# Reordering the first three steps of a two-layer attention kernel: products earlier, x tiles asked for sooner, one table load

**Profiler page.** The page is one execution under the profiler, slowest core; times in us unless marked ns, Lnnn a source line. Parts: engine busy times, 40 slices in busy tenths (PEclk is TensorE's granted clock), DMA queues, the critical chain, the costliest instruction groups (busy, mean ns, idle before and its releaser), DMA issues. The chain is left out here.

```text
span 755.8 us, 11398 instructions; the slowest of 8 cores (614.1 to 758.0 us)
## 1 busy us (share of the span) xinstructions
PE 705.7 (93%) x3777; PEld 568.6 (75%) x3777; DVE 397.2 (53%) x978; ACT 327.9 (43%) x922; POOL 229.4 (30%) x481
## 2 busy tenths in 40 slices
PE   2899999999999999999999999898999969899974
PEld 2667878887878878878877887687888845588863
DVE  2577756756756756756756656755323222333311
ACT  3565544544545535535544544643222213344430
POOL 0345444434444444444444444311111122000000
PEclk9999999999999999999999999999999979999998
DMA  6942112111111121111112113256110089300010
GB/s 184 273 164 67 43 36 56 42 47 51 45 50 50 43 53 49 43 52 51 43 39 63 43 35 96 73 169 206 58 56 29 30 287 375 114 1 1 0 57 30
DMA packets 48776, 60.54 MB, mean 80 GB/s; under 512 B 5568, under 2 KB 30912, under 8 KB 48704
## 3 DMA queue, kind: packets, MB, share of 16 engines
q1 hardware_dynamic: 48416, 59.16, 25.2%
q10 hardware_dynamic: 288, 0.52, 0.2%
HBM read 53.74 MB, written 5.93 MB: 79 GB/s over the span
## 5 line engine op out<-in xcount | busy, mean ns | idle before, releaser
L111 PE MATMUL core_a_pj<-core_wide_h,core_a_store 128*128 128x512 f32 x504 | 210.7, 418 | 13.9 <-DVE core_wide_l L1265 13.9
L113 PE MATMUL core_a_pj<-core_wide_h,core_a_store 128*128 128x512 f32 x504 | 201.1, 399 | 0.0
L112 PE MATMUL core_a_pj<-core_wide_l,core_a_store 128*128 128x512 f32 x504 | 200.6, 398 | 0.0
L111 PEld LDWEIGHTS core_a_pj<-core_wide_h,core_a_store 128*128 128x128 f32 x504 | 96.4, 191 | 31.1 <-DVE core_a_store L1273 13.8
L113 PEld LDWEIGHTS core_a_pj<-core_wide_h,core_a_store 128*128 128x128 f32 x504 | 96.1, 191 | 22.8
L112 PEld LDWEIGHTS core_a_pj<-core_wide_l,core_a_store 128*128 128x128 f32 x504 | 96.7, 192 | 17.5
L1177 ACT ACTIVATE core_a_p<-core_a_sc,core_a_nmax 128x128 f32<-128x128 f32 (+6 forms) x112 | 76.9, 687 | 69.7 <-DVE core_a_nmax L1461 66.4
L1573 POOL TENSOR_TENSOR core_a_roped<-core_a_xcos,core_a_xsin 128x128 f32<-128x128 f32 x112 | 76.2, 699 | 99.9 <-DVE core_a_xsin L1517 99.9
L1163 ACT ACTIVATE core_a_aT<-core_a_tr 128x512 f32<-128x512 f32 (+2 forms) x80 | 37.5, 469 | 149.3 <-PE core_a_tr L726 149.3
L1461 DVE TENSOR_REDUCE core_a_nmax<-core_a_sc 128x1 f32<-128x128 f32 (+6 forms) x112 | 77.5, 692 | 3.8
L741 PE MATMUL core_a_o<-core_a_v,core_a_aT 128*128 128x128 f32 x448 | 62.5, 283 | 0.6 <-DVE core_a_og L1498 0.5
(11 more groups left out here) (185 smaller groups left out, 1108.2 us busy)
## 6 DMA issues: line engine op xcount, KB each, us to landing
raw<-in_w_in_a SPq DMA_DIRECT2D x62, 256.0 KB, 2.8
raw<-in_w_out_a SPq DMA_DIRECT2D x16, 256.0 KB, 3.3
core_own_w<-in_w_b SPq DMA_DIRECT2D x16, 256.0 KB, 7.3
core_w_out_b<-in_w_out_b SPq DMA_DIRECT2D x2, 2048.0 KB, 19.9
core_oin<-in_x SPq DMA_DIRECT2D x7, 512.0 KB, 6.6
scratch_o<-core_a_og SPq DMA_DIRECT2D x56, 64.0 KB, 1.5
core_oin<-scratch_o SPq DMA_DIRECT2D x7, 512.0 KB, 4.8
core_a_p<-in_x SPq DMA_DIRECT2D x7, 512.0 KB, 4.3
```

The lines of the kernel that those rows point to most:

```text
L111: pe.matmul(out, stat[0], mov[0], start=first, stop=False)
L112: pe.matmul(out, stat[0], mov[1], start=False, stop=False)
L113: return pe.matmul(out, stat[1], mov[0], start=False, stop=last)
```

**Timings so far.**

- time, median of 3: 763.43 us
- the profiled execution's own time: 760.25 us
- spans of cores 0 to 3: 614.1, 668.5, 753.0, 755.8 us
- spans of cores 4 to 7: 758.0, 754.3, 757.0, 755.7 us
- TensorE busy on the core of the page: 705.7 us, 93% of its span of 755.8 us
- core 4, 20 to 30 us: TensorE busy, granted clock, DMA share: 7.19 us, 0.96, 0.95
- core 4, 30 to 40 us: 9.79 us, 0.87, 0.88
- core 4, 40 to 50 us: 8.06 us, 0.83, 0.43
- core 4, 50 to 60 us: 10.00 us, 1.00, 0.48

**Task.**

```python
h = _rmsnorm(x, norm_a[l])
q, k, v, g = jnp.split(h @ w_in_a[l], [A_QK, 2 * A_QK, 2 * A_QK + A_WIDTH], axis=-1)
q = _rope(q.reshape(b, s, 2 * A_HEADS, A_HEAD_DIM), pos)
k = _rope(k.reshape(b, s, 2 * A_HEADS, A_HEAD_DIM), pos)
...
s = jnp.einsum('bqhd,bkhd->bhqk', q, k, preferred_element_type=jnp.float32) * (A_HEAD_DIM ** -0.5)
p = _masked_softmax(s, q_pos, k_pos).reshape(b, A_HEADS, 2, sq, -1)
a = p[:, :, 0] - lam * p[:, :, 1]
return jnp.einsum('bhqk,bkhe->bqhe', a.astype(v.dtype), v)
...
o = _rmsnorm(o, subln_a[l]) * (1.0 - lam_init)
o = o.reshape(b, s, A_WIDTH) * jax.nn.silu(g)
x = x + o @ w_out_a[l]
```

**Patch.** TensorE does the rest of tile 1's products in step 1 ahead of the first turn, then four items of tile 2 ahead of the first scores; step 2 goes on with tile 2 from its fifth item. x tile 2 is asked for in the prologue, and later ones one step sooner; its split moves ahead of step 1 on ScalarE and into step 0 on VectorE. The tables of cos and sin of tiles 1 and on come in one load. The gains and masks are prepared in step 1, and the row factors and the scaling of the rotation one step later.

```diff
@@ SyncE
-                for p, t in enumerate(role.tiles[1:], 1):
-                    sp.dma_start(cs[:, p, :], dram["cs"][:, t * 96:(t + 1) * 96]).then_inc(cs_loaded, 16)
+                if late:
+                    load_xT(2)
+                t = role.tiles[1]
+                sp.dma_start(cs[:, 1:N, :], dram["cs"][:, t * 96:(t + N - 1) * 96].rearrange("p (t n) -> p t n", n=96)).then_inc(cs_loaded, 16)
...
             def step(c, proj, mid, old, tail):
+                if late and c + 3 < N:
+                    load_xT(c + 3)
                 if c + 2 < N:
-                    load_xT(c + 2)
                     load_xin(c + 2)
@@ TensorE
                 elif c == 1:
-                    first = 4
+                    project(1, range(4, KC))
+                    first = KC
+                elif late and c == 2:
+                    project(2, range(4, 6))
+                    first = 6
...
-                if proj:
+                if proj and first < cut:
                     project(c, range(first, cut))
+                if late and c == 1:
+                    wait(pe, proj_free, 1)
+                    project(2, range(0, 4))
...
-                if proj and cut < KC:
+                if proj and first <= cut < KC:
                     project(c, range(cut, KC))
@@ ScalarE
+                    if c == 1:
+                        act.wait_ge(lam_step, 2)
+                        for j in range(2):
+                            act.activation(lams[:, 2 + j:3 + j], lams[:, j:j + 1], ACT.Exp).then_inc(lam_exp, 1)
                     if fill and c == STEPS:
                         hi("o", 0, 0)
                     else:
                         queries_keys(m)
                 if late and c == 1:
-                    split_x(2)
                     square_x(2)
...
-                if c == 0:
-                    act.wait_ge(lam_step, 2)
-                    for j in range(2):
-                        act.activation(lams[:, 2 + j:3 + j], lams[:, j:j + 1], ACT.Exp).then_inc(lam_exp, 1)
...
                 if late and c == 1:
+                    split_x(3)
                     prepare(c, proj)
-                    split_x(3)
...
-                if n == KC - 1:
-                    square_x(1)
+            if late:
+                split_x(2)
+            square_x(1)
             run_steps(step)
@@ VectorE
-                    dve.wait_ge(cs_loaded, 16 * (N - 1))
+                    dve.wait_ge(cs_loaded, 16)
...
-                    else:
+                    elif c > 1:
                         queries_keys(m)
...
                     dve.scalar_tensor_tensor(out=gated, in0=gtanh, scalar=1.0, in1=pj[:, m % 2, 384:512],
                                              op0=ALU.add, op1=ALU.mult).then_inc(proj_free, 1)
+                    if c == 1:
+                        prepare_gains()
+                        prepare_masks()
+                        queries_keys(m)
...
-                if late and c == 1:
-                    split_x(2)
+                if 1 <= c < N:
+                    scale_rotation(c)
                 if proj:
...
-                if c == 0:
-                    prepare_constants()
+                if late and c == 0:
+                    split_x(2)
+                if c == 1:
+                    finish_gains()
...
-                if c + 1 < N:
-                    scale_rotation(c + 1)
@@ GpSimd
-                if c + 1 < N:
-                    token_factor(c + 1)
+                if 1 <= c < N:
+                    token_factor(c)
```

More of the change, by code:

```diff
@@ L1292, in prepare_gains, with finish_gains @@
                 dve.tensor_reduce(lams[:, 0:2], lamp.rearrange("p (a n) -> p a n", a=2), AX.X, ALU.add).then_inc(lam_step, 1)
+            def finish_gains():
                 dve.wait_ge(lam_exp, 2)
@@ L1298, in prepare_gains, with prepare_masks @@
                 dve.tensor_scalar(sub, sub, 0.5 * (1.0 - LAM_INIT), None, ALU.mult).then_inc(setup, 1)
-            def prepare_constants():
-                prepare_gains()
+            def prepare_masks():
                 dve.wait_ge(masks_loaded, 48 if role.shared else 32)
```

**Estimate beforehand.** TensorE, busy without a break from about 50 us, was taken as the bound, so early gains would stand. Tile 1's keys 0.8 us sooner, with the clock counted unchanged, led to 762.6 us, range 760.2 to 764.4.

**Outcome.** New time over old: 1.0215, so slower.

The changed kernel takes 780.57 us (780.42 to 781.66) against 764.51 us of the kernel before: a ratio of 1.0215, with an interval of 1.0198 to 1.0232. It is slower by 16 to 17 us; 762.6 us had been forecast, in a range that ended at 764.4.

A forecast was written before the change was run, and what follows sets the result against it.

The forecast's parts named there:

- the first stop: TensorE's 2.80 us stop before the first turn of queries and keys, to be filled with twelve products of tile 1.
- 0.8 us sooner: Keys of tile 1, which the transpose of tile 0's probabilities awaits: forecast near 40.7 us instead of 41.51.
- 1.9 had been counted: VectorE's last maximum of tile 0: forecast at about 34.0 instead of 35.9 us, from splitting x tile 2 early.
- 6.7 had been counted: Chain on VectorE and ScalarE from tile 0's last maximum to tile 1's keys: forecast to take 6.7 us.
- 5.65 + 0.75 - 0.3: Maximum to keys before, 5.65 us; plus VectorE's weight item no longer hidden, 0.75; less a scaling leaving the chain, about 0.3.
- the slower case: TensorE's long stop holds the clock at 1.2 GHz through scores and most next products: 1.7 us more lost, about 764.4 us.
- nothing is removed: The change only puts twelve products of tile 1 into TensorE's first stop and twelve of tile 2 behind it.
- All of it stays: Between maximum and keys, ScalarE's square, weight item and x tile (36.25 to 38.96 us) and VectorE's low halves remain.
- I count the clock as unchanged: TensorE trades several short stops for one of about 4 us, with no clock gain or loss counted.

**Why the prediction was wrong.**

Main cause: in each of the first steps SyncE now asks first for the x tile three ahead, and this request waits until its buffer is free, that is until VectorE has split the tile two before it, which lies there. The rows for the squares and the weight item, whose own buffers are free, stand behind it in SyncE's order. On core 4 they went out in step 2 at 33.93 and 34.56 us before, and at 40.41 and 41.04 us after, so that ScalarE waited 6.28 us for the rows, and TensorE 4.54 us for the copy that ScalarE does next. With this one request moved behind the other two, and all else of the change kept, the kernel took 762.5 us against 762.38 (ratio 0.9994); with SyncE's new requests for x tiles alone put into the kernel before it took 783.3 us (1.0271), more than the changed kernel's 780.57 (1.0215).

Point by point:

- "From about 50 us on TensorE is busy without a break, so a gain or loss of the first steps should stand in the end unchanged": that it stands is right, though in the changed kernel the stops go on to 71 us on core 4. On core 3 the turns of queries and keys are 17.0 us late from tile 4 on, and the span is 17.4 us longer.
- The twelve products of tile 1 fill the first stop, and TensorE is through tile 2's products near 36 us instead of 40: right. In the changed kernel core 4 was through them at 34.53 us (41.22 - 6.69); with the request moved back core 3 was through at 36.01 us (40.12 - 4.11). The stop before the first turn, 2.80 us on core 4 and 3.18 on core 3, is gone.
- The keys of tile 1 set the next transpose: right. That they come 0.8 us sooner held on core 3 with the request moved back, and by luck. Before, the maximum of tile 0 ended there at 35.14 us and the keys at 40.79; then they ended at 33.84 and 39.97 us, 0.82 us sooner. The maximum came 1.30 us sooner where 1.9 had been counted, and the chain from it to the keys took 6.13 us where 6.7 had been counted: two errors of 0.6 us that cancel. The 6.7 is a slip, since the prediction's own terms, 5.65 + 0.75 - 0.3, make 6.1. (Its 764.4 for the slower case is one too: 762.6 + 1.7 is 764.3.)
- On other cores the 0.8 us did not come. On core 4, from whose rows the 1.9 us was read, the maximum of the changed kernel came no sooner, 23.0 us behind the core's first product in both kernels: ScalarE now waited 2.71 us for the rows of x tile 2, ahead of the weight item whose low half VectorE makes before its maximum. Over cores 2 to 7, and counted from each core's first product, the transpose that the keys release came 0.2 us sooner on average with the request moved back, between 1.6 sooner and 1.8 later, and 2.4 us later in the changed kernel. So a small part of the loss lies ahead of the keys; moving the request back removed it too, but what made it is not shown.
- The step that failed is a term put at nothing without a reason: the wait for the loads of steps 2 to 4. The prediction says "nothing is removed" and, of the work between the maximum and the keys, "All of it stays", and of the work that is so: on core 4 of the changed kernel that chain took 6.12 us (34.96 to 41.08). But the sum ends at tile 1's keys and takes for granted that the loads behind them come when they did. They came 6.5 us and more later, and behind the keys TensorE on core 4 stood another 4.54, 3.33 and 2.45 us. The text never asked what the moved request waits for. The trace before had it: VectorE's split of x tile 3 ended at 40.22 us, and the request for tile 5 cannot go before that split ends, wherever it stands. The prediction's case for a slower kernel was the clock, 764.4 us; the case that came true was missing.
- The delay feeds itself. On core 4 of the changed kernel the late square of tile 4 holds up ScalarE's half of the weight item to 46.23 us, VectorE's half, for which it waits 4.73 us, to 46.97, and the maximum behind it to 48.87; so the split of tile 4 ends at 51.10 us, and the next request, which it frees, goes out at 51.12. The rows go out 6.5 us later than before in step 2, 10.9 in step 3 and 13.4 in step 4 (63.56 against 50.13 us). The losses do not simply count such requests: core 2, where one comes too late, lost 8.5 us, core 3 with two 17.4, and cores 4 to 7 with three 12.0 to 24.3, on average 17.8.
- "I count the clock as unchanged": wrong, and on core 3 it is where the 0.82 us went once the request was moved back. After the single stop of 4.11 us the granted clock there was 0.71 from 40 to 50 us, against 0.83 before. The same work, from the transpose to the turn of tile 2, took 5.73 us (40.12 to 45.85) against 4.53 (40.94 to 45.47); the turn of tile 3 started at 53.23 us against 53.27. The windows of core 3, before:

```profile
30.00:40.00 10.00, 9.23 (x39) 6.67 (x37) 5.79 (x13) 6.18 (x16) 3.95 (x9) 0.87 0.78 249
40.00:50.00 10.00, 8.95 (x39) 6.91 (x39) 7.00 (x22) 6.68 (x18) 4.99 (x11) 0.83 0.45 143
```

and with the request moved back:

```profile
30.00:40.00 10.00, 6.00 (x30) 4.17 (x28) 6.36 (x22) 7.57 (x20) 2.65 (x6) 0.95 0.73 226
40.00:50.00 10.00, 9.88 (x39) 7.63 (x41) 6.32 (x19) 5.75 (x17) 5.10 (x11) 0.71 0.69 211
```

At two levels, 1.2 and 2.4 GHz, a mean of 0.71 is 5.8 us at the lower one, and 0.83 is 3.4 us; the 2.4 us between them cost half of that, the 1.2 us by which the same work took longer. The short stops were traded for one long one, and its price came back as clock. In the changed kernel a slower TensorE is the smaller part of the loss: for the same 4274 matmuls TensorE was busy 1.6 to 8.4 us longer on cores 4 to 7, whose spans grew by 12.0 to 24.3 us.

No run here shows a gain in time from asking for x tiles sooner: on core 4 the request for tile 5 went out at 39.99 us against 40.24, as its buffer came free, and as the first of its step it cost the two loads behind it 6.5 us and more. The Trainium skill's page "DMA: Bandwidth & Descriptors", in its rules for kernel authors, advises to "Issue the DMA early, do compute, wait on its semaphore late"; a request that has to wait for its buffer could not be issued early here.

What was not tried: the single load of cos and sin by itself. It is part of the kernel that took 762.5 us, so together with the rest of the change it costs nothing that can be seen.

**What to carry to other kernels.**

Before a request is moved forward in an issuing queue, ask what it waits for, and when that happens in the trace before: a request that waits for its buffer goes out no sooner, and holds up everything placed behind it. Put in each step first what can go at once, and last what must wait. A gain counted along the engines' orders holds only if the loads that they wait for come when they did.

**What the runs showed of the hardware that was not expected.**

With every engine's work unchanged, one request's place in SyncE's queue moved the time by over 2%: 780.57 against 762.5 us. While core 4 worked in short bursts between its stops, from 40 to 50 us of the changed kernel, TensorE was busy 4.23 us and was granted 0.50 throughout, the lower of the two levels. The Trainium skill's page "TensorE: Matmul & The Clock Gate", in its Part 1, gives 1.2 GHz to an array that has been idle; this window agrees, in which it was idle for more than half of the time, and so does the 0.71 behind the stop of 4.11 us with the request moved back.
